# Expert down product as three fp32r passes of high and low parts, with the split weight overlaid on half of the residual tiles

**Profiler page.** The page is one execution under the profiler, slowest core; times in us unless marked ns, Lnnn a source line. Parts: engine busy times, 40 slices in busy tenths (PEclk is TensorE's granted clock), DMA queues, the critical chain, the costliest instruction groups (busy, mean ns, idle before and its releaser), DMA issues. The chain is left out here.

```text
span 3389.9 us, 39367 instructions
## 1 busy us (share of the span) xinstructions
PE 3167.2 (93%) x15067; PEld 2523.3 (74%) x15067; DVE 1611.7 (48%) x2306; ACT 1410.7 (42%) x2237; POOL 413.6 (12%) x431
## 2 busy tenths in 40 slices
PE   6998999898969999969998999999989899999999
PEld 5666999686847676757776877777777778888787
DVE  4336868524665656562221222232266575655443
ACT  4325758533436666653522333333353332322111
POOL 0001110000122222110000000000000032221332
PEclk9999979899979999989999999999999999999999
DMA  2344221302158777661233222232264223232531
GB/s 83 85 128 124 57 57 29 106 19 101 44 202 296 278 286 271 236 198 45 87 97 95 63 75 63 64 123 81 63 220 156 78 75 90 75 94 75 208 106 53
DMA packets 239035, 397.23 MB, mean 117 GB/s; under 512 B 43511, under 2 KB 158270, under 8 KB 226562
## 3 DMA queue, kind: packets, MB, share of 16 engines
q1 hardware_dynamic: 214226, 346.96, 31.9%
q10 hardware_dynamic: 9072, 30.94, 2.3%
q0 software_dynamic: 15552, 16.82, 1.7%
HBM read 362.41 MB, written 95.65 MB: 135 GB/s over the span
## 5 line engine op out<-in xcount | busy, mean ns | idle before, releaser
L2743 DVE TENSOR_TENSOR moe_wgu_low<-moe_raw,moe_wgu_high 128x2048 fp32r<-128x2048 f32 x92 | 206.7, 2288 | 180.2 <-ACT moe_wgu_high L2701 180.2
L210 PE MATMUL ga_gate<-second_h_high,ga_ws_high 128*128 128x512 f32 x512 | 232.0, 453 | 0.0
L211 PE MATMUL ga_gate<-second_h_low,ga_ws_high 128*128 128x512 f32 x512 | 204.6, 400 | 0.0
L212 PE MATMUL ga_gate<-second_h_high,ga_ws_low 128*128 128x512 f32 x512 | 204.6, 400 | 0.0
L2669 PE MATMUL moe_down<-moe_raw_down,moe_ht 128*128 128x512 f32 x376 | 169.2, 593 | 1.7 <-ACT moe_ht L2733 1.7
L2701 ACT ACTIVATE moe_wgu_high<-moe_raw 128x2048 fp32r<-128x2048 f32 x92 | 170.8, 1907 | 0.0
L3689 ACT ACTIVATE ga_row<-ga_turned 128x256 f32<-128x256 f32 (+4 forms) x96 | 44.6, 464 | 276.0 <-PE ga_turned L3603 276.0
L210 PE MATMUL pr_acc<-second_h_high,pr_ws_high 128*128 128x512 f32 x352 | 147.2, 418 | 12.0 <-DVE pr_stage L3043 8.4
L210 PE MATMUL moe_up<-moe_wgu_high,moe_xt_high 128*128 128x512 f32 x376 | 152.3, 405 | 4.2 <-DVE moe_xt_low L2749 4.2
L3376 POOL TENSOR_TENSOR up_sum<-up_raw 128x512 f32<-128x512 f32 x21 | 28.1, 1337 | 1033.0 <-DVE up_sum L3276 884.6
L210 PE MATMUL up_bank<-second_h_high,up_w_high 128*128 128x512 f32 x352 | 139.2, 395 | 12.4 <-DVE up_w_low L3276 10.7
(11 more groups left out here) (583 smaller groups left out, 7937.7 us busy)
## 6 DMA issues: line engine op xcount, KB each, us to landing
moe_raw<-in_w_expert_gate_dram SPq DMA_DIRECT2D x32, 1024.0 KB, 8.4
moe_raw<-in_w_expert_up_dram SPq DMA_DIRECT2D x32, 1024.0 KB, 7.3
moe_raw_down<-in_w_expert_down_dram SPq DMA_DIRECT2D x32, 1024.0 KB, 7.5
scratch_expert_rows<-moe_y ACTq DMA_DIRECT2D x47, 512.0 KB
ga_w<-in_w_in_dram SPq DMA_DIRECT2D x32, 512.0 KB, 4.1
scratch_gates<-ga_stage SPq DMA_DIRECT2D x64, 256.0 KB, 3.6
mb_spare<-scratch_gates SPq DMA_DIRECT2D x32, 512.0 KB, 3.6
up_raw<-in_w_gate_dram SPq DMA_DIRECT2D x22, 512.0 KB, 4.2
```

The lines of the kernel that those rows point to most:

```text
L210: nc.tensor.matmul(out, w[0], x[0], start=start, stop=False)
L211: nc.tensor.matmul(out, w[0], x[1], start=False, stop=False)
L212: return nc.tensor.matmul(out, w[1], x[0], start=False, stop=stop)
L2743: nc.vector.tensor_tensor(wgu[i % 2][1][:, :, m, :], raw[(2 * i + m) % RAW][:].rearrange("p (c n) -> p c n", n=FF), wgu[i % 2][0][:, :, m, ...
```

**Old kernel.**

| what | value |
|---|---|
| the profiled execution's own time | 3391.66 us |
| its span | 3389.9 us |
| PE, DVE, ACT busy over the whole span | 93%, 48%, 42% |
| expert stage, first to last down product | 992 to 1452 us |
| PEclk (granted TensorE clock) from 1100 to 1300 us, share of full speed | 1.00 |
| DMA share from 1100 to 1300 us | 0.77 |
| silu on ACT (L2726), mean in the stage | 387 ns |
| hidden product on DVE (L2758), mean in the stage | 418 ns |
| copy of turned hidden on ACT (L2733), mean in the stage | 386 ns |

**Task.**

```python
def block_fn(args):
    tok, wt, e = args
    xb = h_pad[tok]                                   # 128 x 1024
    hidden = jax.nn.silu(xb @ w_gate[e]) * (xb @ w_up[e])   # 128 x 256
    return (hidden @ w_down[e]) * wt[:, None].astype(hf.dtype)  # 128 x 1024
...
x = x + _hierarchical_moe(_rms_norm(x, norm_ffn_g[l]), ...)
```

**Patch.** The down product becomes three fp32r passes, for which the down weight and the turned hidden rows get high and low parts. ScalarE makes the high parts and VectorE the low ones; the hidden row's parts are in `ht`, the weight's in a single pair `moe_down_ws` of 128 x 2048 each, which lies over the second half of `X`. In the memory-attention stage ahead, tiles 4 to 7 of `X` are therefore stored to DRAM; they are reloaded at the start of the second block. In ScalarE's and VectorE's lists the weight split of block i-1 stands at the head of iteration i. On VectorE the split of gate and up is divided: the second half (up) now stands behind the hidden product. The raw down slot is freed by the low parts and not by the product.

```diff
+            self.down_parts = pair(self, "moe_down_ws", [P, 2 * D], overlaid)
         self.X = sb("X", [P, ST, D])
...
             for t in range(ST):
+                if t >= ST // 2:
+                    sp.wait_ge(added, t + 1)
+                    sp.dma_start(k.scratch["x_rows"][tile_cols(t), :], k.X[:, t, :]).then_inc(k.x_spilled, 16)
...
             def multiply_down(i):
-                loaded(pe, i, 2)
-                pe.wait_ge(h_copied, i + 1)
+                pe.wait_ge(h_lows, i + 1)
                 pe.wait_ge(y_ready, i)
                 for c in range(2):
+                    pe.wait_ge(down_lows, 2 * i + c + 1)
                     for h in range(2):
-                        last = nc.tensor.matmul(down[:, h * HALF:(h + 1) * HALF], ht[:, c, :], ...)
+                        last = add_product(nc, down[:, h * HALF:(h + 1) * HALF], part(ht, slice(None), c, slice(None)),
+                                           part(w_down, ...), c == 0, c == 1)
...  (ScalarE)
+            def split_down(i):
+                loaded(act, i, 2)
+                if i:
+                    act.wait_ge(downs, i)
+                for c in range(2):
+                    nc.scalar.activation(w_down[0][:, c * D:(c + 1) * D], raw_down[i % RAW_DOWN][:, c * D:(c + 1) * D],
+                                         ACT.Copy).then_inc(down_highs, 1)
             x_high(0)
+            act.wait_ge(k.x_spilled, 16 * ST // 2)
             for i in range(N):
+                if i:
+                    split_down(i - 1)
                 if i + 1 < N:
                     split_up(i + 1)
...
-                nc.scalar.activation(ht[:, :, :], h_turned[:, 0:2, :], ACT.Copy).then_inc(h_copied, 1)
+                nc.scalar.activation(ht[0][:, :, :], h_turned[:, 0:2, :], ACT.Copy).then_inc(h_highs, 1)
+            split_down(N - 1)
...  (VectorE)
             for i in range(N):
+                if i:
+                    split_down(i - 1)
                 if i + 1 < N:
-                    split_up(i + 1)
+                    split_up(i + 1, 0)
                 dve.wait_ge(silus, i + 1)
...
                 if i + 1 < N:
+                    split_up(i + 1, 1)
                     x_low(i + 1)
+                h_low(i)
+            split_down(N - 1)
...  (second block)
+            for t in range(ST // 2, ST):
+                sp.dma_start(k.X[:, t, :], x_rows[:, t, :]).then_inc(k.x_reloaded, 16)
```

More of the change, by code:

```diff
@@ L147, in __init__ @@
         self.raw_in = [ctx.enter_context(nc.semaphore(f"expert_weights_in{s}")) for s in range(RAW + RAW_DOWN)]
+        with ExitStack() as overlaid:
+            self.sb("x_first_half", [P, ST // 2, D], ctx=overlaid)
+            self.down_parts = pair(self, "moe_down_ws", [P, 2 * D], overlaid)
         self.X = sb("X", [P, ST, D])
+        self.x_spilled = ctx.enter_context(nc.semaphore("x_spilled"))
+        self.x_reloaded = ctx.enter_context(nc.semaphore("x_reloaded"))
         self.ident = sb("ident", [P, P])
@@ L2576, in run_experts @@
         hidden = k.sb("moe_hidden", [P, 2, P], ctx=ctx)
-        ht = k.sb("moe_ht", [P, 2, BLK], ctx=ctx)
+        ht = pair(k, "moe_ht", [P, 2, BLK], ctx)
+        w_down = part(k.down_parts, slice(None))
         y = [k.sb(f"moe_y{b}", [P, D], ctx=ctx) for b in range(2)]
@@ L2582, in run_experts @@
         down = k.ps("moe_down", [P, D], ctx)
-        (turns, x_highs, x_lows, ups, silus, hiddens, h_turns, h_copied,
+        (turns, x_highs, x_lows, ups, silus, hiddens, h_turns, h_highs, h_lows, down_highs, down_lows,
          downs, y_ready, stored0, stored1) = k.sems(
-            "moe", "turns x_highs x_lows ups silus hiddens h_turns h_copied "
+            "moe", "turns x_highs x_lows ups silus hiddens h_turns h_highs h_lows down_highs down_lows "
             "downs y_ready stored0 stored1")
@@ L2614, in down_slot_free @@
             if i >= RAW_DOWN:
-                engine.wait_ge(downs, i - RAW_DOWN + 1)
+                engine.wait_ge(down_lows, 2 * (i - RAW_DOWN) + 2)
         @block.sync
@@ L2662, in multiply_down @@
             def multiply_down(i):
-                loaded(pe, i, 2)
-                pe.wait_ge(h_copied, i + 1)
+                pe.wait_ge(h_lows, i + 1)
                 pe.wait_ge(y_ready, i)
-                w = raw_down[i % RAW_DOWN][:].rearrange("p (c n) -> p c n", n=D)
                 for c in range(2):
+                    pe.wait_ge(down_lows, 2 * i + c + 1)
                     for h in range(2):
-                        last = nc.tensor.matmul(down[:, h * HALF:(h + 1) * HALF], ht[:, c, :],
-                                                w[:, c, h * HALF:(h + 1) * HALF], start=(c == 0), stop=(c == 1))
+                        last = add_product(nc, down[:, h * HALF:(h + 1) * HALF], part(ht, slice(None), c, slice(None)),
+                                           part(w_down, slice(None), slice(c * D + h * HALF, c * D + (h + 1) * HALF)),
+                                           c == 0, c == 1)
                 last.then_inc(downs, 1)
@@ L2687, in _ @@
                 pe.wait_ge(hiddens, i + 1)
-                pe.wait_ge(h_copied, i)
+                pe.wait_ge(h_lows, i)
                 for c in range(2):
@@ L2739, in _, with split_up @@
         def _(dve):
[L2740 to L2745, removed]
+            def split_up(i, m):
+                dve.wait_ge(up_highs, 2 * i + m + 1)
+                nc.vector.tensor_tensor(wgu[i % 2][1][:, :, m, :],
+                                        raw[(2 * i + m) % RAW][:].rearrange("p (c n) -> p c n", n=FF),
+                                        wgu[i % 2][0][:, :, m, :], ALU.subtract).then_inc(up_lows, 1)
             def x_low(i):
@@ L2749, in x_low, with split_down, h_low @@
                 nc.vector.tensor_tensor(xt[1][:, :, :], turned[:, :, :], xt[0][:, :, :], ALU.subtract).then_inc(x_lows, 1)
+            def split_down(i):
+                for c in range(2):
+                    dve.wait_ge(down_highs, 2 * i + c + 1)
+                    nc.vector.tensor_tensor(w_down[1][:, c * D:(c + 1) * D], raw_down[i % RAW_DOWN][:, c * D:(c + 1) * D],
+                                            w_down[0][:, c * D:(c + 1) * D], ALU.subtract).then_inc(down_lows, 1)
+            def h_low(i):
+                dve.wait_ge(h_highs, i + 1)
+                nc.vector.tensor_tensor(ht[1][:, :, :], h_turned[:, 0:2, :], ht[0][:, :, :], ALU.subtract).then_inc(h_lows, 1)
             x_low(0)
             for i in range(N):
+                if i:
+                    split_down(i - 1)
                 if i + 1 < N:
-                    split_up(i + 1)
+                    split_up(i + 1, 0)
                 dve.wait_ge(silus, i + 1)
@@ L4195, in add_experts @@
                 x = k.X[:, t, :]
+                if t == ST // 2:
+                    dve.wait_ge(k.x_reloaded, 16 * ST // 2)
                 for c in range(2):
```

**Outcome.** The edit cost 0.91% of the run time.

The changed kernel takes 3399.64 us median (3394.37 to 3417.36, four runs) against 3372.27 us for the kernel before, measured beside it. The ratio is 1.0091, with a 95% interval of 1.0049 to 1.0134: slower by about 0.9%. The two medians lie 27 us apart.

What follows compares the result with a forecast made beforehand. PE set the pace at about 10.0 us a block; a two-block loop at 10.6 us would take over. Forty-six blocks at 0.5 to 0.6 us add about 25 us, the last about 2: 3402 us, range 3382 to 3422 us.

Steps and rivals of the forecast that it cites:

- PE, full at 10.0 us a block, gives back 0.7 us of them: Expert stage, down product on PE: 3.6 us a block becomes 2.9 us, saving 0.7 us a block, 33 us in all.
- A ring over two blocks takes over, 21.2 us for two: Expert stage: 10.8 us from up product to hidden-row copy, then 10.4 us to up(i+2); 10.6 us a block against 10.0.
- Even without the ring, the up low part behind the hidden product gives 10.1 us a block: Expert stage: up product, hidden copy and product, up and token low parts chain to 10.1 us, turning PE's saving into waiting.
- DVE's added work is on the path only through its order: Expert stage: DVE gains down low parts, about 2.29 us a block, has room by the average, but works in fixed order.
- About 25 us for 46 blocks and 2 for the last: Expert stage: forty-six blocks lose 0.5 to 0.6 us each, about 25 us; the last block's unhidden split adds about 2.
- Spill and reload cost little: The spill and reload of `X` tiles lie beside other work and should cost little; no size given.

**Why the prediction was right.**

The forecast was slower, 3402 us, in a range of 3382 to 3422 us; measured were 3399.64 us, 0.9% slower. The main cause is ScalarE's copy of the down weight's high part, about 1.9 us at the head of its list in each block: with these copies left out and all else kept, the kernel took 3373.40 us, within noise of the 3368.49 us of the kernel before. The copies lie on a ring of releases through ScalarE (ACT), VectorE (DVE) and TensorE (PE) that closes over two blocks.

- *PE, full at 10.0 us a block, gives back 0.7 us of them.* The 10.0 us hold for the 46 steps from the first to the last down product (460 us), not for 457.30 us over 47 blocks. The gain is right in kind, slightly too large. The forecast set 3.6 us of busy time, which holds the end of the last matmul beside the start of the next operation, against 2.9 us of starts. From its first matmul to the start of the next operation the plain down product took 3.44 us (1202.52 to 1205.96), and the three passes take 2.88 us (1203.52 to 1206.40). With neither part of the down weight made and the low part of the up weight again ahead of the hidden product the kernel took 3351.59 us, 0.45% faster than before; its blocks in which PE had no gap took 9.39 us against 10.01, 0.62 us less. The gain exists, but the work that makes the parts costs more than it. The Trainium skill ("FP8 and Floating Point Precision", TensorE Precision Notes) says that true FP32 takes four passes through the array. The trace nearly agrees: a plain down matmul takes 3.44 / 4 = 0.86 us, and one fp32r pass 0.23 us from start to start.
- *A ring over two blocks takes over, 21.2 us for two.* Right, and the size nearly so: 10.92 us from an up product to the copy of hidden rows (forecast 10.8), then 10.13 us to the up product two blocks after the first (forecast 10.4 us), 21.05 us together. That the ring spans two blocks was shown by a store copy made 0.43 us shorter: two blocks together became 0.43 us shorter, not each of them. In that kernel without either part of the down weight, two blocks took 19.14 us instead of 21.03, less by the 1.89 us of the high copies.
- *Even without the ring, the up low part behind the hidden product gives 10.1 us a block.* Slightly too long. With the down high parts left out, up products stood 10.01 us apart, and with the moved split alone the kernel took 3371.79 us against 3368.49 us, no difference beyond the noise. The sum added whole durations, but a step can start before the recorded end of the one ahead of it: the hidden product is recorded from 1214.35 for 0.42 us, and VectorE's next step starts at 1214.69.
- *DVE's added work is on the path only through its order.* Right. With the down low parts left out, DVE had 2.4 us less to do in each block and the kernel stayed at 3398.97 us; DVE waited for ACT's gate high part instead (3.27 us a block in place of 0.39).
- *About 25 us for 46 blocks and 2 for the last.* The traces give 24.0 and 3.4 us. About 2 of the 24.0 us lie in the first block, at a lower granted clock (0.73 against 0.84), which the forecast did not count; the ring itself made about 22. *Spill and reload cost little.* Right: from the last store copy to the end the two traces differ by 1.1 us.

By the average, ACT was busy 368 of 484 us and DVE 395 after the change; neither was full. The Trainium skill ("Perfetto Trace Analysis", Optimizing Scalar/DVE Operations) has this case: ScalarE and VectorE may cause bubbles on other engines without being saturated. The trace agrees: 38.7 us of PE's idle time ends with the token low part.

**What to carry to other kernels.**

Before moving work from the full engine to two that look half idle, write down the ring of releases through all engines' lists, count over how many iterations it closes, and add the new steps to it: a step on the ring costs its length divided by that count, even where every engine keeps slack. To tell which of two added steps lies on it, leave out each alone and look where the wait goes; a freed step that turns into a wait was not on the ring. Leaving a step out can also show the next path close behind it: without the high copies, two others stood at the old 10.01 us a block. And where a profile holds a disturbed stretch, compare stages from landmark to landmark, not spans.

**What the runs showed of the hardware.**

In the changed kernel with the low part of the up weight put back ahead of the hidden product, PE was busy only 3.32 of 5.00 us from 1230 us on, and the granted clock then fell: from about 1234.5 us to 1237.5 us the up product's matmuls started 0.43 us apart instead of 0.23 us, the lower of the clock's two levels (1.2 against 2.4 GHz), though PE had taken up work again at 1233.13 us. From 1000 to 1420 us the clock averaged 0.98 there and 1.00 in the changed kernel. Seven of the 46 blocks went this way and took 11.7 us instead of 10.1; in the other short blocks PE idled no less (1.7 to 1.9 us a block against 1.6 to 1.7), and the clock held. So a bubble on PE can cost more than its own length, though not each time. At the smaller bubbles of the changed kernel's middle blocks, 1.1 to 1.4 us in a short block, the clock held in all of them.

GpSimd's indirect DMA instruction that loads the down weight of a spare block took 0.987 us before and 2.757 us after, on the lines view; 0.987 us again with the down low parts left out, and 2.275 us with the high parts left out. It is released by the down low part, just as DVE goes on with the gate low part. The Trainium skill ("SBUF — State Buffer", SBUF: two separate sides) tells of DMA descriptors held up on GpSimd while VectorE holds a port that the two share; that this port is the cause here no run shows. It cost nothing: ScalarE, which reads the load first, had no idle time before its copies of the down weight.
